# Two projection blocks started from an unshifted h, in a decoder layer on eight cores

**Trace summary.** The page is one execution under the profiler, slowest core; times in us unless marked ns, Lnnn a source line. Parts: engine busy times, 40 slices in busy tenths (PEclk is TensorE's granted clock), DMA queues, the critical chain, the costliest instruction groups (busy, mean ns, idle before and its releaser), DMA issues. The chain is left out here.

```text
span 863.6 us, 11362 instructions; the slowest of 8 cores (836.4 to 863.6 us)
## 1 busy us (share of the span) xinstructions
PE 720.2 (83%) x4375; PEld 618.5 (72%) x4375; DVE 472.1 (55%) x687; ACT 245.9 (28%) x434; POOL 223.4 (26%) x217
## 2 busy tenths in 40 slices
PE   0529898888997587998838799798799989999995
PEld 0328688776666466886637799794468989999995
DVE  4799568267567999979811133232664363333201
ACT  5243324362442233321011112163342012222101
POOL 0020214324325964999821000000431000000000
PEclk9859998799999688999968899999589877888898
DMA  8992762128276354532049999896701699877500
GB/s 256 296 321 97 260 200 75 29 75 240 70 197 181 99 146 139 164 101 85 25 174 244 243 223 227 176 298 214 263 1 29 232 325 327 247 235 233 161 1 25
DMA packets 105128, 149.67 MB, mean 173 GB/s; under 512 B 46001, under 2 KB 73073, under 8 KB 104818
## 3 DMA queue, kind: packets, MB, share of 16 engines
q1 hardware_dynamic: 104786, 147.89, 58.7%
q10 hardware_dynamic: 288, 1.05, 0.3%
HBM read 125.78 MB, written 23.13 MB: 172 GB/s over the span
## 5 line engine op out<-in xcount | busy, mean ns | idle before, releaser
L995 PE MATMUL prep_ps_s<-h_hi,h_w_hi 128*128 128x512 f32 x256 | 111.2, 434 | 35.2 <-ACT prep_stage L713 24.8
L995 PE MATMUL prep_ps_s<-h_lo,h_w_hi 128*128 128x512 f32 x256 | 106.3, 415 | 0.0
L995 PE MATMUL prep_ps_s<-h_hi,h_w_lo 128*128 128x512 f32 x256 | 105.9, 414 | 0.0
L1834 PE MATMUL tail_ps_b<-tail_h,weights_ring 128*128 128x130 f32 x704 | 97.8, 313 | 3.0 <-DVE tail_h L1790 3.0
L1834 PEld LDWEIGHTS tail_ps_b<-tail_h,weights_ring 128*128 128x128 f32 x704 | 96.5, 226 | 4.3 <-issue 3.2
L995 PEld LDWEIGHTS prep_ps_s<-h_hi,h_w_hi 128*128 128x128 f32 x256 | 51.5, 201 | 53.2 <-issue 15.2
L1364 PE MATMUL recur_ps_own<-h_own,weights_ring 128*128 128x130 f32 x448 | 61.5, 291 | 7.7 <-DMA weights_ring<-w_tail_dram 7.5
L979 DVE TENSOR_TENSOR prep_gu<-prep_r,h_x_k 128x324 f32<-128x324 f32 (+51 forms) x59 | 61.0, 1033 | 6.3 <-POOL prep_r L816 4.5
L1364 PEld LDWEIGHTS recur_ps_own<-h_own,weights_ring 128*128 128x128 f32 x448 | 58.2, 206 | 8.1 <-DMA weights_ring<-w_tail_dram 7.9
L981 DVE TENSOR_TENSOR prep_r<-prep_r,prep_gu 128x324 f32<-128x324 f32 (+51 forms) x59 | 61.4, 1040 | 2.0
L1797 DVE SCALAR_TENSOR_TENSOR tail_u<-tail_ps_b,tail_taps,tail_u 128x128 f32<-128x128 f32 x88 | 30.9, 351 | 56.0 <-ACT tail_u L1741 54.5
(11 more groups left out here) (248 smaller groups left out, 1220.0 us busy)
## 6 DMA issues: line engine op xcount, KB each, us to landing
weights_ring<-w_tail_dram SPq DMA_DIRECT2D x106, 512.0 KB, 7.1
pa_wa<-w_ada_dram SPq DMA_DIRECT2D x40, 512.0 KB, 14.8
h_raw<-w_in_dram SPq DMA_DIRECT2D x25, 514.0 KB, 5.6
proj_dram<-prep_stage SPq DMA_DIRECT2D x32, 256.0 KB, 2.6
keys_dram<-prep_ring SPq DMA_DIRECT2D x8, 512.0 KB, 5.6
prep_x<-proj_dram SPq DMA_DIRECT2D x8, 512.0 KB, 5.4
value_dram<-prep_ring SPq DMA_DIRECT2D x8, 512.0 KB, 5.3
recur_keys<-keys_dram SPq DMA_DIRECT2D x32, 128.0 KB, 5.7
```

The costliest lines, as they stand in the source:

```text
L995: mm = pe.matmul(ps[half][:], w, h, start=q == 0 and i == 0, stop=q == KD - 1 and i == 2)
L1834: mm = pe.matmul(out_of(i, rhs.shape[-1]), g.ring[:, c % RING_T, j * P:(j + 1) * P], rhs[:, n], start=n == 0, stop=n == total - 1)
```

**Timings so far.**

| what | us |
|---|---|
| time, median of 2 runs (870.69 to 871.18) | 870.93 |
| the profiled execution: its time / the span on its slowest core | 864.95 / 863.6 |
| TensorE busy, VectorE busy, ScalarE busy, GpSimd busy | 720.2, 472.1, 245.9, 223.4 |
| x summed; rstd spread to all partitions | 21.24; 34.08 |
| first block product; last block's result leaves PSUM | 63.64; 156.77 |
| TensorE's period in a full block: one pair of 512-column matmuls | 0.47 |
| so one full block, 24 pairs | 11.2 |
| wait of TensorE for the weights of block 2, until 91.34 | 3.22 |
| second stage: first solve step, last solve step, last block product | 279.8, 428.4, 435.1 |

**Computes.**

```python
mod = (c_act @ w_ada[l] + b_ada[l])[:, None, :]
shift1, scale1, gate1, shift2, scale2, gate2 = jnp.split(mod, 6, axis=-1)
h = modulate(rmsnorm(x, norm1_w[l]), shift1, scale1)   # norm * (1 + scale) + shift
proj = h @ w_in[l]                                     # 1024 x 1024 by 1024 x 6672
sb_qkv, dn_qkv, dn_z, dn_b, dn_a, br_gates = jnp.split(proj, IN_SPLITS, axis=-1)
dn_qkv = jax.nn.silu(causal_dwconv(dn_qkv, dn_conv_w[l]))
...
o_b = gated_delta_rule(dq, dk_, dv_, g, beta)          # a triangular solve in each chunk of 64
```

**Patch.** Blocks 0 and 1 become the stored a/b block and the first attention-key block, which came from the second stage; they are computed from h without its shift. The shift's share of their result, a column of 128 values for each block, is computed by TensorE and added as the bias of the copy out of PSUM. The shifted h is made behind them and overwrites the unshifted one. The scale is computed by TensorE straight from `w_ada` and c, without VectorE's folds. The query blocks stand between the key blocks, with a PSUM tile of their own. The first stage now has ten blocks, the second fifteen.

```diff
-B_K, B_Q, B_V, B_SBK, B_SBV, N_PROJ = 1, 5, 9, 17, 21, 25
+B_K, B_V, B_SBV, N_PROJ = 2, 10, 21, 25
+K_AT, Q_AT, B_SBK = (2, 3, 5, 7), (4, 6, 8, 9), (1, 18, 19, 20)
...
-    LATER = (6, 4, 4, 4, 4, 2, 0, 0, 0)
+    N = B_V
+    STORED = B_K
+    KEYS, QUERIES = {n: b for b, n in enumerate(K_AT)}, {n: b for b, n in enumerate(Q_AT)}
     GROUPS = (1, 0, 2, 3, 4)
+    LATER = (0, 0, 2, 3, 3, 4, 2, 4, 3, 3)
+    COLUMNS = {5: 2, 7: 3}
     A_SLOTS = KD
+    FIRST = [(n, k) for k in range(KD) for n in (0, 1)]
+    SECOND = [(2, 0), (2, 1), (3, 0), (2, 2), (3, 1), (2, 3), (2, 4), (3, 2), (2, 5), (3, 3), (2, 6), (2, 7),
+              (3, 4), (3, 5), (3, 6), (3, 7)]
...
+    def ps_of(n, cols):
+
+        if n in QUERIES and n < N - 1:
+            return ps_q[:, cols.start - HALF:cols.stop - HALF]
+        return ps[{5: 0, 7: 1, N - 1: 0}.get(n, n % 2)][:, cols]
+
+    def freed(n):
+
+        return {5: 2, 7: 3, 6: 4, 8: 6, N - 1: 5}.get(n, n - 2)
...
             load_a(0, k)
-        sp.wait_ge(sum_done, KD - 1)
         sp.dma_start(mask_row, d["mask"][0:1]).then_inc(ld_mask, 16)
         for name in ("b_ada", "norms", "dn_norm", "dn_head"):
             sp.dma_start(g.small[name][:], d[name]).then_inc(ld_small, 16)
+        for n in (0, 1):
+            load_block(n)
         for k in range(KD):
             load_a(1, k)
-        for s in range(2):
-            sp.dma_start(raw[:, s], d["w_in"][s]).then_inc(ld[s], 16)
+        for n in (2, 3):
+            sp.wait_ge(hi_done, n - 1)
+            sp.dma_start(raw_of(n), d["w_in"][n][:, 0:KD * P]).then_inc(ld[n % 2], 16)
+            sp.dma_start(taps[:, n], d["w_in"][n][:, KD * P:BLK]).then_inc(ld_taps, 16)
...
+            if n < STORED:
+                act.wait_ge(bias_set, 1)
+                act.wait_ge(lo_done, n + 3)
+                act.activation(stage[:, s], ps_of(n, cols), ACT.Identity, bias=bias[:, n:n + 1]).then_inc(out_done, 1)
+                return
...
+        split(0)
+        split(1)
         act.wait_ge(step, 2)
         for k in range(KD):
+
             act.wait_ge(xn_done, k + 1)
+            act.activation(g.h_hi[:, k], xT(k), ACT.Copy, scale=g.mod[:, KD + k:KD + k + 1]).then_inc(plain_hi, 1)
+        for k in range(KD):
+            act.wait_ge(plain_lo, k + 1)
             act.activation(xT(k), xT(k), ACT.Copy, scale=g.mod[:, KD + k:KD + k + 1]).then_inc(xs_done, 1)
-            if k == KD - 3:
-                split(0)
-            if k == KD - 2:
-                split(1)
-        for k in range(KD):
-            act.wait_ge(hf_done, k + 1)
-            act.activation(g.h_hi[:, k], hf[:, k % 2], ACT.Copy).then_inc(hh_done, 1)
-            act.activation(g.h_own[:, k], hf[:, k % 2, T0:S], ACT.Copy).then_inc(own_done, 1)
+            if k >= KD - 2:
+                split(k - KD + 4)
+        modulated(0)
+        modulated(1)
         evacuate(0)
-        for n in range(1, N):
-            b = n - B_Q
+        evacuate(1)
+        for k in range(2, KD):
+            modulated(k)
...
+        def plain_low(k):
+
+            dve.wait_ge(plain_hi, k + 1)
+            dve.scalar_tensor_tensor(g.h_lo[:, k], xT(k), g.mod[:, KD + k:KD + k + 1], as_f32(g.h_hi[:, k]),
+                                     ALU.mult, ALU.subtract).then_inc(plain_lo, 1)
...
-        dve.wait_ge(c_done, 1)
-        for k in range(KD):
-            if k == 4:
-                dve.wait_ge(std_done, 1)
-                dve.reciprocal(rstd_tok[:], std_tok[:]).then_inc(rtok_done, 1)
-                dve.wait_ge(rtok_done, 1)
-                dve.tensor_tensor(hf[:, 0].rearrange("p (t n) -> p t n", t=TILES),
-                                  g.const[:, C_IDENT:C_IDENT + P].unsqueeze(1).to_broadcast([P, TILES, P]),
-                                  rstd_tok[:].unsqueeze(2).to_broadcast([P, TILES, P]), ALU.mult).then_inc(diag_done, 1)
-            condition(0, k)
+        dve.wait_ge(std_done, 1)
...
-        dve.wait_ge(mod_done, 1)
+        dve.wait_ge(scale_read, KD)
         dve.tensor_tensor(g.mod[:, KD:2 * KD], ps_mod[:, KD:2 * KD], g.small["b_ada"][:, KD:2 * KD], ALU.add).then_inc(step, 1)
         dve.wait_ge(step, 1)
         dve.scalar_tensor_tensor(g.mod[:, KD:2 * KD], g.mod[:, KD:2 * KD], 1.0, g.small["norms"][:, 0:KD],
                                  ALU.add, ALU.mult).then_inc(step, 1)
+        dve.wait_ge(step, 2)
+        for k in range(2, KD):
+            normalise(k)
+            if k < 5:
+                plain_low(k - 2)
         for k in range(KD):
+            if k < 5:
+                plain_low(k + 3)
             condition(1, k)
-            if k < 4:
-                normalise(k + 2)
-        normalise(KD - 2)
-        normalise(KD - 1)
-        dve.wait_ge(mod_done, 2)
+        dve.wait_ge(mod_done, 1)
         dve.tensor_tensor(g.mod[:, 0:KD], ps_mod[:, 0:KD], g.small["b_ada"][:, 0:KD], ALU.add).then_inc(step, 1)
         dve.wait_ge(step, 3)
         dve.wait_ge(mask_done, 1)
         masked(0)
-        for k in range(1, KD):
+        masked(1)
+        low_part(0)
+        dve.wait_ge(bias_done, 1)
+        dve.tensor_copy(bias[:], ps_bias).then_inc(bias_set, 1)
...
+        def scale(k):
+
+            pe.wait_ge(ld_a[k], 16)
+            for m in range(KD):
+                mm = pe.matmul(ps_mod[:, KD + m:KD + m + 1], wa[:, k, m * P:(m + 1) * P], g.c_act[:, k:k + 1],
+                               start=k == 0 and m == 0, stop=k == KD - 1, skip_group_check=True)
+            mm.then_inc(scale_read, 1)
...
+        pe.wait_ge(c_done, 1)
+        for k in range(KD):
+            scale(k)
...
+        for n, k in FIRST:
+            if (n, k) == (0, KD - 1):
+                columns(1)
+            tile(n, k)
+        pe.wait_ge(step, 3)
+        for n in range(2):
+            for k in range(KD):
+                mm = pe.matmul(ps_bias[:, n:n + 1], raw[:, n, k * P:(k + 1) * P], g.mod[:, k:k + 1], start=k == 0, stop=k == KD - 1)
+        mm.then_inc(bias_done, 1)
...
-    for name, count in (("k", PAIRS), ("q", PAIRS), ("v", HEADS), ("sbk", PAIRS), ("sbv", PAIRS)):
-        for b in range(first[name], first[name] + count):
+    for name, start, count in (("sbk", 0, 1), ("k", 0, 2), ("q", 0, 1), ("k", 2, 1), ("q", 1, 1), ("k", 3, 1), ("q", 2, 2),
+                               ("v", 0, HEADS), ("sbk", 1, PAIRS - 1), ("sbv", 0, PAIRS)):
+        for b in range(first[name] + start, first[name] + start + count):
             part = block(win, b * P)
```

More of the change, by code:

```diff
@@ L108, in project_a @@
     taps = ph.sb("taps", [P, B_V, W_EXTRA])
+    bias = ph.sb("bias", [P, 2])
     stage = ph.sb("stage", [P, 2, S])
-    raw, ld, w_hi, w_lo = g.raw, g.ld, g.w_hi, g.w_lo
-    ps = [ph.ps(f"s{i}", [P, S]) for i in range(2)]
-    ps_ss, ps_mod = ph.ps("ss", [P, S]), ph.ps("mod", [P, 5 * KD])
+    raw, ld = g.raw, g.ld
+    shared = []
+    for name, shape, dt in (("x_sq", [P, 2, S], F32), ("w_two", [P, 2, KD, P], F32R), ("k_sq", [P, 2, S], F32)):
+        use = Scope(nc, "pa_" + name)
+        shared.append(use.sb(name, shape, dt))
+        use.close()
+    sq, w_two, k_sq = shared
+    ps, ps_q = [ph.ps(f"s{i}", [P, S]) for i in range(2)], ph.ps("q", [P, HALF])
+    ps_ss, ps_mod = ph.ps("ss", [P, S]), ph.ps("mod", [P, 5 * KD + 2])
+    ps_bias = ps_mod[:, 5 * KD:5 * KD + 2]
     ld_small, ld_c, ld_x, ld_a = ph.sem("ld_small"), ph.sem("ld_c"), ph.sems("ld_x", KD), ph.sems("ld_a", A_SLOTS)
-    ld_ones, ld_const, ld_mask = ph.sem("ld_ones"), ph.sem("ld_const"), ph.sem("ld_mask")
+    ld_ones, ld_const, ld_mask, ld_taps = ph.sem("ld_ones"), ph.sem("ld_const"), ph.sem("ld_mask"), ph.sem("ld_taps")
     st = ph.sems("st", 2)
-    c_done, acc_done, eps_set = (ph.sem(n) for n in ("c_done", "acc_done", "eps_set"))
+    c_done, acc_done, eps_set, scale_read = (ph.sem(n) for n in ("c_done", "acc_done", "eps_set", "scale_read"))
     sq_done, sum_done, ss_done, std_done, rtok_done = (ph.sem(n) for n in ("sq_done", "sum_done", "ss_done", "std_done", "rtok_done"))
@@ L119, in project_a @@
     mod_done, step, xn_done, xs_done = (ph.sem(n) for n in ("mod_done", "step", "xn_done", "xs_done"))
+    plain_hi, plain_lo, plain_read, bias_done, bias_set = (
+        ph.sem(n) for n in ("plain_hi", "plain_lo", "plain_read", "bias_done", "bias_set"))
     hf_done, own_done, hh_done, hl_done = (ph.sem(n) for n in ("hf_done", "own_done", "hh_done", "hl_done"))
@@ L124, in project_a, with w_hi, w_lo, raw_of @@
     block = ph.stack.enter_context(nc.Block())
-    N = B_V
-    STORED = B_K
     def cols_of(n):
-        return slice(S - QN if n >= B_Q else 0, S)
+        return slice(S - QN if n in QUERIES else 0, S)
     def stores_before(n):
         return sum(m % 2 == n % 2 for m in range(min(n, STORED)))
+    def w_hi(n):
+        return {2: w_two[:, 0], 3: w_three[:, 0]}.get(n, g.w_hi[:, n % 2])
+    def w_lo(n):
+        return {2: w_two[:, 1], 3: w_three[:, 1]}.get(n, g.w_lo[:, n % 2])
+    def ps_of(n, cols):
[4 more added lines that the diff above has]
```

(170 more changed lines are left out.)

39 lines of the change are left out of this document (26 added, 13 removed).

**Forecast.** The prediction took the first stage's head as bound by the chain ending in h, with TensorE nearly full afterwards. Plus 3 us there and minus 4 in the second stage meant no gain that counts: 870 us, range 859 to 880.

**Outcome.** The kernel now needs 2.1% more time.

The changed kernel is slower. Its median is 903.47 us over 11 runs (885.97 to 918.3), against 870.56 us over 10 runs of the kernel before (858.29 to 880.65), 32.9 us more. Over the fast runs alone, those that a lower granted clock on one die did not lengthen, the ratio is 1.0209, with a 95% interval of 1.0136 to 1.0283, or about 18 us. So it is slower beyond the noise, but how much slower a whole time does not tell well, since the last stage takes 180 us on a core at a granted clock of 0.96 and 201 us at 0.82 (cores 5 and 0 of the kernel before); in the changed kernel it is 180 us at 0.96 and 204 us at 0.82 (cores 0 and 4). The quickest cores of the two traces are 836.4 and 870.8 us long, 34.4 us apart.

A forecast was written before the change was run, and what follows sets the result against it.

The forecast's parts named there:

- The scale ready near 44 us, the first block product near 46.5: Head of the first stage: the scale made on TensorE lets the first block product start 17 us earlier.
- its worst case: Head of the first stage: scale on a slow clock, 3.57 us a group; with VectorE's queue, another 8 us, about 882 us.
- TensorE waits some 5 us for the shift's folds, and 5 us more in blocks 2 and 3: First stage: shift's folds share VectorE with low parts, 5 us; blocks 2 and 3 go at 2.5 us per h piece, 5.
- Some 4 us of small waits vanish among the query blocks: First stage, query blocks: some 4 us of small waits gone, counted as minus 4 towards the stage's end.
- The moved block adds 11.2 us to the first stage: First stage: it takes over one full block from the second stage, 11.2 us, counted as plus 11.
- The forecast 162 us for the end of the stage: First stage: minus 4, plus 11, minus 4 put its end near 162 us, 3 us later than before the change.
- Most of the removed block is not on the second stage's path: Second stage: VectorE is busy 38.75 of 40 us, TensorE 27.13, so only some 4 us near its end come back.
- The named way to the other side: Slow-clock scale and VectorE's queue hold first blocks another 8 us, second stage returns nothing: about 882 us; slower by over 2%: 0.05.

**Why the prediction was wrong.**

The main cause of the slower kernel is VectorE's queue in the first stage, and the slow scale on TensorE is the second: what TensorE waits for comes later. The second stage starts 37.4 us later (199.2 against 161.8 us, median of the cores), and three terms account for it. The places of the later folds in VectorE's queue cost 16.6 us: when only their order was changed, the second stage started at 182.6. The scale on TensorE, most of it at half the speed that was forecast, costs 13.2 us: with VectorE folding it again the start was 186.0. Both together gave 171.2. The low parts of the unshifted h, new work for VectorE, cost the last 10.3 us: almost left out on top of both, the start was 160.9, where the kernel before has 161.8.

Point by point:

- **The scale ready near 44 us, the first block product near 46.5.** It failed, and it is the first step that did. The first product came at 57.3 us. The prediction took 1.95 us for a group of eight small products, its price when warm, and left 3.57 us to its worst case. On core 0 all eight groups took about 3.5 us, 27.6 us in sum; on four of the eight cores the last three groups ran partly at the fast rate, and the sum was still 24.5 us. Being ahead of the norm's sums in TensorE's queue they also moved rstd from 34.1 to 45.3 us on core 0, by 11.2 us where 5 were forecast. With the scale back on VectorE the first product came at 43.6 us, 17.9 us earlier than in the kernel before, so starting from the unshifted h gains what was forecast at this mark; the way the scale was made took it back.
- **TensorE waits some 5 us for the shift's folds, and 5 us more in blocks 2 and 3.** The first wait was 4.88 us on core 0, but it says too little. What counts is when the shifted h is whole: its last low part moved from 76.4 to 114.2 us. The forecast named the low parts beside the folds in VectorE's queue and mis-sized them: eight of them are new, and almost leaving them out brought the second stage 10.3 us earlier, on top of the other two edits.
- **Some 4 us of small waits vanish among the query blocks.** It failed by the most. The forecast gave the later folds no cost. The three later groups of sums, which waited for nothing in the kernel before, now wait 2.9, 7.7 and 6.7 us, two of them right behind a block whose convolution stands ahead of their folds. Moving seven of the 24 folds ahead brought 16.6 us.
- **The moved block adds 11.2 us to the first stage.** Not while VectorE sets the pace. With two thirds of the products of the moved block left out of the changed kernel, 7.5 us of TensorE's time, the second stage started 0.8 us earlier; with the same taken from a later key block, in the kernel with the order of the folds and the scale both put right, it started 0.1 us later. TensorE's products hide behind VectorE there. The forecast 162 us for the end of the stage was a sum of TensorE's work, and the start of 160.9 us in the kernel without the three costs is close to it: there TensorE is busy for 108.2 of the 116.6 us from its first product on, and its longer work, the moved block in it, eats the 18.5 us of the earlier start. So TensorE's sum was near the mark, but it was not what set the stage.
- **Most of the removed block is not on the second stage's path.** This held as far as the traces can tell: 4 us were forecast to come back, 0.6 did (287.6 against 288.2 us), and in the other runs with the same second stage it took 282.5 to 288.6 us.

The named way to the other side, a slow scale and VectorE's queue, had the right actors. It gave them 8 us and 882 us in all, where the two cost 13.2 and 26.9 us (16.6 and 10.3) at the start of the second stage.

**What to carry to other kernels.**

When a change lets TensorE start earlier, add up the queue of the engine that feeds it, from the new start to the last thing that TensorE needs, and not TensorE's own work. Where one engine's in-order queue holds both a block's epilogue and work that the next step needs, put the needed work ahead of the epilogue: here one table of counts was worth 16.6 us. A gain at the start is also only worth what the stage's busiest engine leaves of it: with the costs taken out, TensorE had 19.2 us more work in the stage and started it 18.5 us earlier. And price a stream of small matmuls by the slower of the rates that the trace shows, above all at the start of a kernel.

**What the hardware showed beyond that.**

**A busy TensorE can stay slow.** In the changed kernel TensorE ran 1-column products almost alone and without a gap from 20 to 54 us. On core 0 an instruction took 0.22 us, the rate of sixteen in 3.57 us, as in the sums that followed a long wait; sums in a running stream of products took 1.84 us for sixteen, half of that. The granted clock in windows of core 0 (length, busy us of PE, PEld, DVE, ACT, POOL, PEclk, DMA, GB/s):

```profile
20.00:30.00 10.00, 9.95 (x47) 9.98 (x48) 0.41 (x1) 0.46 (x1) 0.00 (x0) 1.00 1.00 296
...
162.00:170.00 8.00, 0.53 (x3) 0.54 (x3) 6.91 (x6) 3.83 (x4) 2.48 (x2) 0.70 0.09 25
170.00:182.00 12.00, 12.00 (x57) 12.00 (x57) 1.36 (x2) 0.02 (x1) 0.00 (x0) 0.50 0.49 160
```

The clock fell during the wait of 7.73 us that ends at 169.47 us. From 170 to 182 us it is 0.50 of full, the 1.2 GHz level, and that is where the sums take 3.57 us. In the head the column says 1.00, but instructions with the same operand shapes take as long as at 0.50. The first clock record of core 0 begins at 62.8 us and nothing is recorded ahead of it, so there the level is read from the durations and not from the column.

It is not the 1-column shape as such that keeps the engine slow. Core 2 of the same trace, the same last 48 instructions of the scale that took 10.24 us on core 0, and windows beside them:

```profile
45.42 7.13 PE L462 MATMUL pa_ps_mod<-c_act,pa_wa 128*128 128x1 f32 x48
```

```profile
46.00:49.20 3.20, 3.20 (x31) 3.20 (x30) 2.48 (x2) 2.58 (x3) 1.48 (x1) 1.00 0.21 27
50.00:52.40 2.40, 2.40 (x12) 2.40 (x12) 1.23 (x1) 0.00 (x0) 2.40 (x2) 0.50 0.82 218
```

From 46 to 49.2 us the clock is at its full level, 2.4 GHz, and an instruction takes 0.11 us; from 50 us it is at 0.50 again and takes 0.21, with TensorE busy throughout. Cores 3, 5 and 6 do much the same, cores 0, 1, 4 and 7 never get there before the first block. Why the clock rises late, or falls while the engine is busy, stays open. The Trainium skill, "TensorE: Matmul & The Clock Gate", section "What's actually happening", says that the throttled state is the default and that activity releases it; the drop in the wait agrees, while in the head an engine that the trace calls fully busy from 20.05 us on runs slowly all the way to its first block product on core 0.

**VectorE's folds slow down beside GpSimd.** A fold takes 1.28 us alone. The last four shift folds of the changed kernel take 9.29 us while GpSimd splits the weights of blocks 2 and 3: two of them take 3.2 us, the first and the last 1.28. VectorE, then GpSimd, core 0 of the changed kernel:

```profile
73.11 1.28 DVE L345 SCALAR_TENSOR_TENSOR pa_hf<-pa_wa,c_act,pa_hf 128x1024 f32<-128x1024 f32 x1
...
75.51 9.29 DVE L345 SCALAR_TENSOR_TENSOR pa_hf<-pa_wa,c_act,pa_hf 128x1024 f32<-128x1024 f32 x4
```

```profile
75.41 3.63 POOL L323 TENSOR_TENSOR pa_w_two_w_two<-pa_stage,pa_w_two_w_two 128x1024 fp32r<-128x1024 f32 x1 [23.31 <-ACT pa_w_two_w_two L237]
79.01 3.32 POOL L323 TENSOR_TENSOR pa_w_three<-pa_stage,pa_w_three 128x1024 fp32r<-128x1024 f32 x1
```

GpSimd suffers too, 3.63 and 3.32 us where it takes 2.4 alone. The folds alone take 5.44 us (the run with the added low parts almost left out, where only the last of them meets a split), so this is some 4 us in the chain to the shift's sums. The convolution, one of whose inputs is in PSUM, is not slowed: its three instructions took 3.92 us from 162.92 us, 1.3 each, around this split, which itself took no longer than alone (GpSimd, same core):

```profile
163.91 2.35 POOL L323 TENSOR_TENSOR h_w_lo<-h_raw,h_w_hi 128x1024 fp32r<-128x1024 f32 x1 [8.49 <-ACT h_w_hi L237]
```

The Trainium skill, "GPSIMD Engine Reference", section "Key points", says that GpSimd shares its SBUF interfaces with VectorE and collides with VectorE instructions that have two SBUF inputs. By that rule the fold (two SBUF inputs) can be slowed and the convolution is not, and the rows agree.
